# A bidirectional SSD/HGRN2 encoder layer: the low parts of the mixer's weights moved from GpSimd to VectorE, the decay products from GpSimd to ScalarE

### What does this kernel compute?

```python
def ssd_chunked(x, dt, A, Bm, Cm):
    """Causal Mamba-2 SSD, chunked. x (b,T,H,P), dt (b,T,H), A (H,), Bm/Cm (b,T,G,N); T % SSD_CHUNK == 0."""
    b, T, H, P = x.shape
    G, N = Bm.shape[2], Bm.shape[3]
    Hg = H // G
    Q = SSD_CHUNK
    c = T // Q
    acs = jnp.cumsum((dt * A).reshape(b, c, Q, G, Hg), axis=2)
    xdt = (x * dt[..., None]).reshape(b, c, Q, G, Hg, P)
    Bc = Bm.reshape(b, c, Q, G, N)
    Cc = Cm.reshape(b, c, Q, G, N)
    mask = jnp.tril(jnp.ones((Q, Q), dtype=bool))[:, :, None, None]
    seg = acs[:, :, :, None] - acs[:, :, None, :]
    Lm = jnp.exp(jnp.where(mask, seg, -jnp.inf))
    CB = jnp.einsum('bctgn,bcsgn->bctsg', Cc, Bc)
    y_diag = jnp.einsum('bctsg,bctsgh,bcsghp->bctghp', CB, Lm, xdt)
    decay_to_end = jnp.exp(acs[:, :, -1:] - acs)
    states = jnp.einsum('bcsgn,bcsgh,bcsghp->bcghpn', Bc, decay_to_end, xdt)
    chunk_decay = jnp.exp(acs[:, :, -1])

def hybrid_mixer(h, ...):
    proj = h @ w_in
    z, xbc, dt_raw, hq, hf, hi, hg, gates = jnp.split(proj, _split_points(IN_WIDTHS), axis=-1)
    branch_a = ssd_branch(z, xbc, dt_raw, ...) @ ssd_w_proj      # conv of 5 taps, SiLU, dt, ssd_chunked both ways, gate, norm
    branch_b = hgrn2_branch(hq, hf, hi, hg, lb, hg_norm) @ hg_w_proj
    ga, gb = jnp.split(jax.nn.sigmoid(gates.astype(jnp.float32)), 2, axis=-1)
    merged = ga * branch_a + gb * branch_b
    return (merged @ w_out).astype(h.dtype)
```

### Which lines change?

VectorE makes the whole low of all blocks of `ssd`, `dt`, `hq`, `z`, `hg`, `ga` and of the first `gb` tile; GpSimd makes none of them. The products of a group's decay are made by ScalarE, as activations that scale the triangle by one column of `da` (four heads, two parts: 8 of 128x128 for each direction), the forward half at `ssd3` and the backward half at `ssd4` of the group before. ScalarE makes some highs earlier in its order, ahead of small copies, and `e` after `cbd`. The places at which VectorE makes lows between its taps are moved.

```diff
@@ -285,16 +285,19 @@
 
 TOKEN_KINDS = ("hq", "z", "hg", "ga", "gb", "pa", "pb", "wo", "gate2", "up2", "last2", "down2")
 
-POOL_ALONE = (("ga", 0, 1), ("pa", 1, 3), ("wo", 0, 1), ("gate2", 0, 1))
-DVE_ALONE = (("ga", 1, 3), ("gate1", 0, 0), ("up1", 0, 0))
+POOL_ALONE = (("pa", 1, 3), ("wo", 0, 1), ("gate2", 0, 1))
+DVE_ALONE = (("gate1", 0, 0), ("up1", 0, 0))
+SSD_TILES = ("ssd", "dt", "hq", "z", "hg", "ga")
 LATE_KINDS = ("gate2", "up2", "last2", "down2")
 
 
 def low_on_dve(block):
 
-    kind, _, b, _ = block
+    kind, arg, b, n = block
     if block[:3] in DVE_ALONE:
         return BLK
+    if kind in SSD_TILES or (kind, arg) == ("gb", 0):
+        return n
     if block[:3] in POOL_ALONE:
         return 0
     if kind in LATE_KINDS:
@@ -1013,6 +1016,15 @@
                     tile_in(TILE["up1", PLAIN - 1])
                 act.activation(quarter_parts[x][0], token_quarter[x], ACT.Copy).then_inc(tqh_ok, 1)
 
+            def decays(g, d):
+
+                act.wait_ge(dt_ok, 4)
+                for part, da in zip(rseg_parts[d], da_parts):
+                    for h in range(HPG):
+                        c = HEADS * d + HPG * g + h
+                        ins = act.activation(part[:, h, :], incl[d], ACT.Copy, scale=da[:, c:c + 1].bitcast(F32))
+                    ins.then_inc(rseg_ok, 1)
+
             def conv_out(i):
 
                 g, q = i // 4, i % 4
@@ -1049,6 +1061,9 @@
                     if arg % 4 == 2:
                         high_until(next_tile(arg, name)[2] + RING + (2 if arg in (2, 14) else 1))
                     conv_out(arg)
+                    if arg == 3:
+                        decays(0, 0)
+                        decays(0, 1)
                 elif name == "tile":
                     kind, a, _, _ = TILES[arg]
                     s = slot[arg % 2]
@@ -1151,11 +1166,12 @@
                     for c in range(1, 4):
                         a = aux_in(u + c)
                         act.activation(ssd["bt"][:, c - 1, :], a[:, 2 * P:3 * P], ACT.Copy).then_inc(aux_free[(u + c) % 4], 1)
+                        if c == 2:
+                            high_until(next_tile(arg, name)[2] + RING)
                 elif name == "ssd2":
                     a = aux_in(u)
                     act.activation(ssd["bt"][0:XT, 3, :], a[0:XT, 2 * P:3 * P], ACT.Copy).then_inc(aux_free[u % 4], 1)
-                    a = aux_in(u + 2)
-                    act.activation(ssd["e"][:, :, :], a[:, :].rearrange("p (h t) -> p h t", t=P), ACT.Exp).then_inc(aux_free[(u + 2) % 4], 1)
+                    high_until(next_tile(arg, name)[2] + RING)
 
                     act.wait_ge(*aux_read(u + 1))
                     for d in range(2):
@@ -1163,11 +1179,19 @@
                             c = HEADS * d + HPG * arg + h
                             ins = act.activation(ssd["cbd"][:, d, h, :], ssd["cbm"][:, d, :], ACT.Copy, scale=m["dt"][:, 0, c:c + 1])
                     ins.then_inc(cbd_ok, 1)
+                    a = aux_in(u + 2)
+                    act.activation(ssd["e"][:, :, :], a[:, :].rearrange("p (h t) -> p h t", t=P), ACT.Exp).then_inc(aux_free[(u + 2) % 4], 1)
                 elif name == "ssd3":
+                    high_until(next_tile(arg, name)[2] + RING)
+                    if arg + 1 < GROUPS:
+                        decays(arg + 1, 0)
                     a = aux_in(u)
                     if arg:
                         act.wait_ge(aux_done, USE["ssd4", arg - 1] + 2)
                     act.activation(ssd["st"][:, :], a[:, :], ACT.Copy).then_inc(aux_free[u % 4], 1)
+                elif name == "ssd4":
+                    if arg + 1 < GROUPS:
+                        decays(arg + 1, 1)
                 elif name == "q_turn":
                     for n in range(2):
                         a = aux_in(u + n)
@@ -1443,20 +1467,32 @@
                     if k < TAPS - 1:
                         own.one(ins)
 
-                    if g and q == 0 and k < TAPS - 1:
+
+
+                    ahead = TILES[t][3] + RING
+                    if g and q == 0 and k < 3:
                         chunks_read(g - 1, k - 1)
-                    if g and q == 1 and k == 2:
-                        chunks_read(g - 1, 3)
-                    if g and q == 1 and k == 3:
-                        scores_read(g - 1)
-                    if g and q == 2 and k in (2, 3):
-                        scores_weighted(g - 1, k - 2)
-                    if k == (3 if q == 1 and g else 1):
-                        low_until(TILES[t][3] + RING + (q == 3))
-                    if i == 2:
-                        low_until(TILES[t][3] + k + 1 + RING)
-                    elif k in (2, 4) and q == 2:
-                        low_until(TILES[t][3] + k // 2 + RING)
+                        if k == 2:
+                            chunks_read(g - 1, 2)
+                            low_until(ahead)
+                    elif g and q == 1 and k < 4:
+                        if k == 1:
+                            scores_read(g - 1)
+                        elif k == 2:
+                            chunks_read(g - 1, 3)
+                        else:
+                            low_until(ahead)
+                    elif g and q == 2:
+                        if k == 1:
+                            low_until(ahead)
+                        elif k < 4:
+                            scores_weighted(g - 1, k - 2)
+                            if k == 3:
+                                low_until(ahead + 1)
+                    elif i == 2:
+                        low_until(ahead + k + 1)
+                    elif k == 1:
+                        low_until(ahead + (q == 3))
                 ins.then_inc(conv_ok, 1)
 
             for name, arg in SEQ:
@@ -1517,7 +1553,7 @@
                         low_until(TILES[arg][3] + RING - 1)
                     elif kind not in ("gate1", "up1"):
 
-                        put_off = 2 if kind in ("pb", "wo") and a == 1 else 0
+                        put_off = 2 if kind in ("pb", "wo") and a == 1 or (kind, a) in (("z", 1), ("hg", 0), ("hg", 1)) else 0
                         low_until(TILES[arg][3] - 1 + RING - put_off)
                     if kind == "gate1" and a == 0:
 
@@ -1718,7 +1754,6 @@
                 elif name == "ssd4":
 
                     g, off = arg, ssd["off"]
-                    low_until(next_tile(arg, name)[3])
                     a = aux_in(u + 1)
                     dve.tensor_tensor(off[:, :, :, :], a[:, :].rearrange("p (d h q) -> p d h q", d=2, h=HPG),
                                       m["dec"][:, 6:8, HPG * g:HPG * (g + 1)].unsqueeze(3).broadcast_to([P, 2, HPG, PD]), mul).then_inc(aux_free[(u + 1) % 4], 1)
@@ -1729,6 +1764,7 @@
                     dve.wait_ge(*aux_read(u))
                     dve.wait_ge(xd_ok, g + 1)
                     dve.tensor_tensor(m["y"][:, 2 * P * g:2 * P * (g + 1)], off[:, 0, :, :].rearrange("p h q -> p (h q)"), ssd["xd"][:, :], add).then_inc(y_ok, 1)
+                    low_until(next_tile(arg, name)[3] + (arg < GROUPS - 2))
                 elif name == "hg1":
                     if arg:
                         dve.wait_ge(aux_done, USE["hg2", arg - 1] + 2)
@@ -1860,17 +1896,6 @@
                         pool.wait_ge(dc_ok, a + 1)
                         qs = heads(ex[:, 0:EE], 4)
                         pool.tensor_tensor(qs, qs, hm["qt"][:, a, :].unsqueeze(1).broadcast_to([P, 4, P]), mul).then_inc(keys_ok, 1)
-                elif name == "ssd1":
-
-                    g = arg
-                    pool.wait_ge(dt_ok, 4)
-                    if g:
-                        pool.wait_ge(aux_done, USE["ssd2", g - 1] + 4)
-                    for d in range(2):
-                        c = HEADS * d + HPG * g
-                        for part, da in zip(rseg_parts[d], da_parts):
-                            pool.tensor_tensor(part, incl[d].unsqueeze(1).broadcast_to([P, HPG, P]),
-                                               da[:, c:c + HPG].bitcast(F32).unsqueeze(2).broadcast_to([P, HPG, P]), mul).then_inc(rseg_ok, 1)
 
 
 # ---- launch: each core its ring of tokens and its order of directions ----
```

### Where does the old version spend its time?

How to read it: one execution, slowest core, us unless ns; L and a number is a source line. 1 busy time by engine, 2 the same in 40 slices (tenths; PEclk the granted TensorE clock), 3 DMA queues, 4 the chain that set the end, 5 groups by cost and what they waited for, 6 DMA issues and landing times. The chain is left out here.

```text
span 932.5 us, 15289 instructions; the slowest of 8 cores (916.7 to 932.5 us)
## 1 busy us (share of the span) xinstructions
PE 875.7 (94%) x5949; PEld 810.7 (87%) x5949; DVE 708.1 (76%) x987; ACT 487.9 (52%) x712; POOL 394.3 (42%) x262
## 2 busy tenths in 40 slices
PE   5898999999999999997978897999999999889997
PEld 5898999999999999986967686799999998668885
DVE  5777989888878864489988989565444467999996
ACT  6434444434434444555454455674555567678875
POOL 0962333324324244334644636565555556740000
PEclk9999999999999999999999898888888899999999
DMA  8422424243233235335432416463222224899995
GB/s 257 146 62 75 103 91 115 88 114 108 74 86 108 92 90 190 119 111 161 136 113 69 139 65 195 124 202 92 69 68 68 69 86 141 257 348 331 332 331 184
DMA packets 37655, 130.64 MB, mean 140 GB/s; under 512 B 4176, under 2 KB 4432, under 8 KB 37456
## 3 DMA queue, kind: packets, MB, share of 16 engines
q1 hardware_dynamic: 37584, 129.66, 44.2%
HBM read 129.12 MB, written 0.52 MB: 139 GB/s over the span
## 5 line engine op out<-in xcount | busy, mean ns | idle before, releaser
L1809 POOL TENSOR_TENSOR wlo<-raw,whi 128x1024 fp32r<-128x1024 f32 (+4 forms) x162 | 294.3, 1826 | 407.9 <-ACT whi L943 407.6
L943 ACT ACTIVATE whi<-raw 128x1024 fp32r<-128x1024 f32 (+3 forms) x264 | 242.0, 937 | 131.5 <-PE slot L671 71.1
L621 PE MATMUL slot<-x_parts,whi 128*128 128x266 f32 (+2 forms) x1376 | 244.3, 299 | 11.9 <-DVE x_parts L1280 10.0
L621 PEld LDWEIGHTS slot<-x_parts,whi 128*128 128x128 f32 (+1 forms) x1376 | 206.1, 201 | 15.4 <-DVE wlo L1248 10.6
L1248 DVE TENSOR_TENSOR wlo<-raw,whi 128x1024 fp32r<-128x1024 f32 (+2 forms) x162 | 179.1, 1137 | 33.0 <-ACT whi L943 31.6
L621 PE MATMUL slot<-x_parts,wlo 128*128 128x266 f32 (+2 forms) x688 | 152.1, 296 | 0.0
L621 PEld LDWEIGHTS slot<-x_parts,wlo 128*128 128x128 f32 (+1 forms) x688 | 116.0, 200 | 0.2
L671 PE MATMUL slot<-x_parts,whi 128*128 128x266 f32 x408 | 77.0, 286 | 2.4 <-DVE u L1343 2.4
L690 PE MATMUL slot<-whi,x_parts 128*128 128x512 f32 x160 | 52.7, 432 | 23.2 <-DVE wlo L1248 19.4
L671 PEld LDWEIGHTS slot<-x_parts,whi 128*128 128x128 f32 x408 | 63.9, 189 | 2.6 <-issue 2.6
L1442 DVE SCALAR_TENSOR_TENSOR ca<-ci,vec,ca 128x532 f32<-128x532 f32 (+1 forms) x64 | 64.2, 1002 | 1.2
(11 more groups left out here) (314 smaller groups left out, 1851.4 us busy)
## 6 DMA issues: line engine op xcount, KB each, us to landing
raw<-w_all SPq DMA_DIRECT2D x198, 512.0 KB, 5.6
raw<-w_core SPq DMA_DIRECT2D x16, 512.0 KB, 4.0
raw<-w_all SPq DMA_DIRECT2D x16, 384.0 KB, 3.7
raw<-w_all SPq DMA_DIRECT2D x16, 320.0 KB, 3.5
h<-x_in SPq DMA_DIRECT2D x8, 266.0 KB, 8.1
row<-rvec SPq DMA_DIRECT2D x1, 2088.0 KB, 12.1
mat<-cmat SPq DMA_DIRECT2D x1, 576.0 KB, 6.0
y_own<-y SPq DMA_DIRECT2D x2, 256.0 KB, 2.4
```

Of the source, the lines that this page charges most:

```text
L621: mm = pe.matmul(s[0:m, BANK * bank:BANK * bank + c], w[b % RING][:, m * i:m * (i + 1)], x(i, u, u + c), start=(i == 0 and n == 0), stop=( ...
L943: ins = act.activation(whi[b % RING][:, c], src, ACT.Copy)
L1809: ins = pool.tensor_tensor(wlo[b % RING][:, v], src[:, v.start - c.start:], whi[b % RING][:, v].bitcast(F32), ALU.subtract)
```

### How fast was the old version?

| | value |
|---|---|
| time, median of 2 runs | 934.98 us (934.14 to 935.82) |
| the profiled execution: time, span of its slowest core (core 2) | 934.47 us, 932.5 us |
| spans and granted clock: cores 2 and 3; the other six | 932.5 and 932.0 us at 0.958 and 0.954; 916.7 to 920.4 us at 0.985 to 0.993 |
| busy share of the span: TensorE, VectorE, ScalarE, GpSimd | 94%, 76%, 52%, 42% |
| busy in 400 to 600 us of core 2: TensorE, VectorE, ScalarE, GpSimd | 172.0, 173.3, 105.8, 105.2 us |
| granted clock in 600 to 760 us: cores 2 and 3; the others | 0.84; 1.00 |
| mean of VectorE's `cbd` sum (L1412, x4) and `y` sum (L1731, x3) in 400 to 600 us | 2010 ns, 1720 ns |
| the waits of TensorE's token tiles in 400 to 600 us: for VectorE's lows, for GpSimd's | 19.4 us, 14.7 us |
| ScalarE's `cbd` products (L1164, 128x128), mean | 387 ns |

### What was predicted before the run?

VectorE's order of work was taken to set the SSD stage's pace. Half of TensorE's 34 us of waits for lows, less about 2 us for highs behind products, gave 15 us off and a forecast of 919 us, range 906 to 935.

### What happened to the run time?

Change in run time: -3.3%.

The change made the kernel faster: 905.94 us in the median of 11 runs against 935.71 us of the kernel before beside it (10 runs), a ratio of 0.9667 with a 95% interval of 0.9636 to 0.9697. The forecast was 919 us, with a range of 906 to 935. On another chip the same two kernels took 902.35 and 925.68 us, a ratio of 0.9755 (0.9733 to 0.9777). The profiled execution took 901.77 us; its slowest core spans 899.6 us, its core 0 895.3 us, and no core's granted clock is under 0.990.

A forecast was written before the change was run, and what follows sets the result against it.

The forecast's parts named there:

- within 2%: Whole kernel: a time within 2% of the kernel before, chance 0.55; faster by over 2% had 0.37, slower by over 2% 0.08.
- VectorE sets the pace and is slowed by GpSimd: SSD stage, 400 to 600 us: VectorE busy 173 us, its order of work sets the pace; it is slowed while GpSimd runs.
- without it a tap takes 0.76 us, a 128-column instruction 0.29: SSD stage with GpSimd idle: tap 0.76 us, 704-column low 0.88, 128-column operation 0.29; stage means 1.00, 1.33 and 1.01.
- VectorE gives back some 46 us, takes on 36, and its load falls by about 10: SSD stage: about 46 us back without GpSimd; 18 whole lows add 23 us, 32 others 13; load falls some 10 us.
- The terms for the taps and for the sums over `cbd` and `y`: SSD stage, VectorE: 46 taps give back 11 us, 16 small taps 11.5, the two sums an estimated 9.
- the 36 us taken on less 14 given back: VectorE's lows in the SSD stage: 23 plus 13 us of added low work, against 14 us given back on 32 lows.
- TensorE gets half of its 34 us of waits for lows back: SSD stage: half of TensorE's 34 us of waits return, less about 2 us for highs: 15 us off, nearly all there.
- Highs that stand behind the products on ScalarE cost about 2 us: ScalarE takes 64 products of 0.39 us, 25 us, and has the room; highs behind them take off about 2 us.
- The clock of 0.84 on cores 2 and 3 of before, in 600 to 760 us, could begin earlier or last longer: Part of the strongest slower case, with TensorE waiting 2 us more in each of four groups: about 945 us.
- the other side: Whole kernel slower: lows queue behind serial taps, highs behind 3.1 us of products; about 945 us; over 2% slower, chance 0.08.

### Why the prediction missed, though its main mechanism was right

The forecast was 919 us (906 to 935), with "within 2%" as the likelier outcome; measured were 905.94 us against 935.71. The main cause of the faster kernel is that GpSimd no longer reads SBUF (the on-chip memory that both engines use) in the SSD stage, and so no longer holds up VectorE, which set the pace there. The number that shows it: with the change in place and GpSimd made to read a constant wherever it had made low parts of the weights ("lows"), for nobody, the cores at the full clock took 924.5 us, against 895.8 to 897.8 with the change and 920.5 to 920.9 before it; made only to write there, 899.3. A second cause, worth 7.7 us, is that ScalarE rounds some blocks (their "highs") earlier in its order; the prediction put it at nothing.

The Trainium skill, SBUF — State Buffer, section Who interferes with whom, says that a VectorE instruction with two SBUF inputs contends with a GpSimd instruction that reads SBUF, and not with one that only writes it. The traces agree on both halves: a tap (one multiply-add of the conv, 128x532) has a mean of 0.914 us beside the idle reads and 0.768 beside the idle writes, with 0.767 beside a silent GpSimd.

Point by point:

- *VectorE sets the pace and is slowed by GpSimd, and without it a tap takes 0.76 us, a 128-column instruction 0.29.* Right, but for the narrow tap, which takes 0.35: the 0.29 had been read from a scaling of that size, not from a tap.
- *VectorE gives back some 46 us, takes on 36, and its load falls by about 10.* Right in direction and too small. From 400 us to the end of the stage, core 0's VectorE was busy 175.7 us and is busy 149.6: some 26 us went. The terms for the taps and for the sums over `cbd` and `y` came out close (9 us for the two sums, as estimated). The lows of the stage added 16.5 us net, where the forecast has the 36 us taken on less 14 given back, 22; a whole one was put at 1.28 us and takes 1.22. And some 11 us came from instructions that the sum left out: 11 scalings of 532 elements went from 0.89 to 0.50 us each, six steps of the softplus polynomial from 0.79 to 0.32, four products of `e` from 1.21 to 0.69, four of `ci` with `rs` from 0.77 to 0.30.
- *TensorE gets half of its 34 us of waits for lows back, for a total of 15 us.* Half was nearly right, and the total was not. On core 0 these waits fell by 19.0 us (31.0 to 12.0), and TensorE's whole idle time in the stage by 18.8, but the 2 us that the forecast took off again for late highs did not come, TensorE's busy time fell by 3.2 us, and 2.7 us came behind the stage. So the stage ended 22.1 us earlier and the core 24.8 us earlier, 10 us more than the sum.
- *Highs that stand behind the products on ScalarE cost about 2 us.* This is the step that failed, by what it left out: a value for the new order on ScalarE. The products keep ScalarE busy for 20.2 us (64 on core 3; each lasts 0.387 us, but four in a row take 1.27), not 25. More than that, the change also makes highs at three earlier places of each group, and the forecast gave that no value. With the old order alone put back, VectorE waited 23.1 us for highs instead of 8.9, TensorE waited 33.5 us for lows instead of 12.1, and cores at the full clock took 905.5 us instead of 897.8. Without those 7.7 us the gain would have been 920.9 - 905.5 = 15.4 us, the size that was forecast. In part that agreement is luck, as VectorE's load had been forecast to fall by 10 us and fell by 26.
- *The clock of 0.84 on cores 2 and 3 of before, in 600 to 760 us, could begin earlier or last longer.* It was named as a danger for the other side alone; the sum has no term for it. The metric is the slowest core. In the profiled execution of before these cores ended at 932 us, some 14 us behind the cores at the full clock. In the kernel after, cores at a reduced clock ended 8 us behind the others (903.9 against 895.8 us in the median, without the execution at 967.29 us), and 5 of its 12 listed executions had none. By the difference to the 22 to 25 us at the full clock, that took some further 5 to 7 us off the first measurement's median: 29.8 us in all. On another chip, where both kernels ran again and most executions of before had no such core either, the medians differ by 23.3 us.

So the predicted gain of 16 us was too small by 6 to 9 us for what the kernel itself does, and by 14 us for the medians of the first measurement. Whether the kernel after is freer of reduced clocks by itself is not settled: the kernel before had such cores in 6 of 7 runs on one chip and in 3 of 7 on the other, the kernel after in 7 of 12 in the first measurement and in none of 4 on the latter.

The parts do not add up, as each is measured with the others in place. The lows put back on GpSimd cost 16 to 18 us, the decay products put back there 9 to 11 and ScalarE's old order 8, in sum 33 or more, while all together are worth 22 to 25. With any one of them put back, these waits of TensorE for lows rise again, from 12 us to 36.6, 23.6 and 33.5. Whether the products gain by being made a group ahead was not taken apart from their leaving GpSimd.

### What carries over to other kernels?

Work moved from GpSimd to a VectorE that seems full can make VectorE less busy, as here from 175.7 to 149.6 us in the stage. Look for instructions of one shape whose mean is well above their minimum, and at what GpSimd does in those microseconds; if they have two SBUF inputs, price the move by the quiet durations. Then follow the chain one engine on: with a fast VectorE, ScalarE's order was worth 7.7 us, a third of the gain at the full clock. And where the metric is the slowest core, compare cores at the same granted clock before giving a number to the code.

### What did the runs show of the hardware?

The hold-up goes with GpSimd's reads, not with its being busy, and it needs no large source: 256 bytes of a constant in each partition, read again and again, stretched wide taps from 0.77 to 0.91 us in the mean, the longest to 1.55, while 55 us of fills left the longest tap at 0.775. The effect falls on short instructions too: a narrow tap of 0.35 us took 0.80 in the mean beside the idle reads and 1.14 on core 0 before the change. There a single one shows that it waits for GpSimd's instruction rather than sharing with it (GpSimd's row first, then VectorE's):

```profile
446.55 2.44 POOL L1809 TENSOR_TENSOR wlo<-raw,whi 128x1024 fp32r<-128x1024 f32 x1
```

```profile
446.77 2.37 DVE L1442 SCALAR_TENSOR_TENSOR ca<-ci,vec,ca 128x128 f32<-128x128 f32 x1
```

The low ends at 448.99 and the tap at 449.14.

Instructions with one SBUF input are not free of it. Before the change, 4 of the 11 scalings of 532 elements on core 0 took 1.18 to 2.44 us instead of 0.50, and each ended about 0.3 us behind the end of a GpSimd instruction. Here is the longest, again with GpSimd's row first:

```profile
450.60 2.40 POOL L1809 TENSOR_TENSOR wlo<-raw,whi 128x1024 fp32r<-128x1024 f32 x1 [1.61 <-ACT whi L943]
```

```profile
450.86 2.44 DVE L1440 TENSOR_SCALAR ca<-ci,vec 128x532 f32<-128x532 f32 x1
```

Beside GpSimd's idle reads all 11 wide scalings kept 0.50 us, and one of 128 columns took 1.01 instead of 0.29; why the wide ones escaped is not shown.

The stretches of reduced clock are not tied to a stage. Before the change, core 3 had a clock of 0.82 at 580 to 740 us, where core 0 had 1.00. In the profiled execution with the idle writes it came early, and TensorE did 743 matmuls in 100 us where core 0 did 810. Core 3 and then core 0 there (the clock is the third number from the end):

```profile
40.00:100.00 60.00, 57.89 (x413) 57.51 (x412) 39.73 (x46) 20.38 (x29) 27.48 (x14) 0.79 0.22 61
100.00:200.00 100.00, 100.00 (x743) 100.00 (x743) 77.50 (x115) 39.52 (x62) 31.02 (x20) 0.83 0.32 92
```

```profile
40.00:100.00 60.00, 57.10 (x447) 56.73 (x446) 45.37 (x53) 23.20 (x33) 28.92 (x14) 0.97 0.21 62
100.00:200.00 100.00, 100.00 (x810) 100.00 (x809) 85.73 (x125) 42.23 (x66) 36.52 (x23) 1.00 0.36 109
```

Both cores run the same program, and core 3, with the reduced clock, ended at 914.2 us, core 0 at 901.0.
